# Halo transfers behind the loads of x, another order in the convolution's norm and in attention's opening

**Profiler page.** One profiled execution on the slowest core, in us unless ns is written; L12 is line 12 of the kernel. 1 busy time (PEld: TensorE's weight loads), 2 busy tenths in 40 slices (PEclk: granted clock), 3 DMA queues, 4 the chain that ended last, 5 costly groups with the idle time before them and its releaser, 6 DMA issues.

```text
span 1235.8 us, 26575 instructions; the slowest of 8 cores (1226.4 to 1235.8 us)
## 1 busy us (share of the span) xinstructions
PE 1076.5 (87%) x8973; PEld 590.6 (48%) x9082; DVE 684.5 (55%) x1184; ACT 742.5 (60%) x1199; POOL 352.4 (29%) x455
## 2 busy tenths in 40 slices
PE   2668859983588889989998998999999999999997
PEld 2446535782354545545555444444444444444443
DVE  3996434255345454454310897888888888822222
ACT  3666444264986688898998698555555555511111
POOL 3875322211025211332310221333343333300000
PEclk9879979996699899999999999999999999999999
DMA  9933141422111111111041585232223322222232
GB/s 242 200 123 105 4 89 25 74 55 34 13 14 14 13 11 25 39 31 32 19 112 29 157 233 132 48 56 52 52 51 61 68 53 34 65 72 103 103 125 96
DMA packets 92019, 88.52 MB, mean 72 GB/s; under 512 B 66320, under 2 KB 69392, under 8 KB 91628
## 3 DMA queue, kind: packets, MB, share of 16 engines
q1 hardware_dynamic: 81168, 64.58, 18.9%
q0 software_dynamic: 10720, 22.24, 11.2%
HBM read 86.84 MB, written 16.78 MB: 84 GB/s over the span
## 4 chain that ended last, share of the span: by engine, by line
PE 67%; DVE 9%; ACT 8%; issue 8%; SPq 3%; DMA 2%; POOL 1%; DVEq 0%; ACTq 0%; POOLq 0%
PE ps L1031 24%; PE ps L1055 12%; PE ps L945 9%; PE ps L970 6%; SPq L543 3%; PE ps L797 2%; ACT nT L1242 2%; ACT R L1150 2%; PE ps L907 2%; DMA win<-win 2%; PE ps L774 2%; PE ps L776 1%; ACT PT L1212 1%; PE ps L891 1%; PE ps L885 1%
## 5 line engine op out<-in xcount | busy, mean ns | idle before, releaser
L1212 ACT ACTIVATE PT<-ps 128x1024 bf16<-128x1024 f32 x320 | 296.1, 1036 | 43.4 <-PE ps L945 41.7
L1031 PE MATMUL ps<-nT,wup 128*128 128x512 bf16 x1374 | 306.2, 380 | 4.9 <-DVE acc L1537 2.9
L1031 PEld LDWEIGHTS ps<-nT,wup 128*128 128x128 bf16 x1408 | 135.2, 97 | 166.1 <-issue 5.6
L1264 ACT ACTIVATE acc<-ps,vecs 128x512 f32<-128x512 f32 x176 | 127.2, 774 | 136.6 <-PE ps L1031 136.6
L945 PE MATMUL ps<-QT,KT 96*128 96x512 bf16 (+6 forms) x672 | 192.5, 375 | 3.7 <-ACT PT L1212 0.9
L970 PEld LDWEIGHTS ps<-Vt,PT 128*128 128x128 bf16 (+1 forms) x2496 | 112.2, 98 | 100.0 <-issue 66.3
L1535 DVE SCALAR_TENSOR_TENSOR acc<-ps,vecs,acc 128x510 f32<-128x510 f32 x176 | 131.0, 744 | 43.0 <-ACT acc L1264 43.0
L970 PE MATMUL ps<-Vt,PT 128*128 128x65 bf16 (+1 forms) x2496 | 133.5, 195 | 23.8 <-ACT PT L1212 10.8
L732 POOL TENSOR_TENSOR actT<-sg,acc 128x510 bf16<-128x510 f32 x88 | 95.8, 1088 | 197.9 <-ACT sg L1271 189.1
L1055 PE MATMUL ps<-wdn,actT 128*128 128x512 bf16 x690 | 151.4, 379 | 0.7
L1537 DVE SCALAR_TENSOR_TENSOR acc<-ps,vecs,acc 128x510 f32<-128x510 f32 x176 | 131.7, 748 | 18.3
(11 more groups left out here) (173 smaller groups left out, 1410.5 us busy)
## 6 DMA issues: line engine op xcount, KB each, us to landing
xt<-xw SPq DMA_DIRECT2D x32, 512.0 KB, 4.2
wup<-wup POOLq DMA_DIRECT2D x22, 512.0 KB, 5.1
xt<-xp SPq DMA_DIRECT2D x16, 512.0 KB, 8.4
h_spill<-h SPq DMA_DIRECT2D x64, 128.0 KB, 2.3
h1r<-h_spill SPq DMA_DIRECT2D x16, 512.0 KB, 4.1
out<-outs SPq DMA_DIRECT2D x15, 512.0 KB, 2.9
wdn<-wdn POOLq DMA_DIRECT2D x22, 256.0 KB, 5.8
swT<-R SPq DMA_DIRECT2D x256, 8.0 KB, 1.8
```

What stands on the lines that cost most here:

```text
L1031: mm = e.matmul(ps[:, b0 + z, :], wups[j % 4][:, kc, z * 128:(z + 1) * 128], nT2[:, kc, k, 0:SEG], start=(kc == 0), stop=(kc == 7))
L1212: e.activation(PTs[g % 3][:nk, 0:w], ps[:nk, b0:b0 + 2, :].rearrange("p b c -> p (b c)")[:, 0:w], AF.Exp, scale=SCALE).then_inc(s_exp, 1)
L1264: e.activation(accs[m % 3][z][:], ps[:, up_bank(m) + z, :], AF.Identity, bias=vecs[:, V_FB + cc:V_FB + cc + 1], scale=vecs[:, V_FW + cc * ...
```

**Timings so far.**

| what | value |
|---|---|
| median of 3 executions | 1232.93 us (1232.85 to 1235.07) |
| profiled execution, its own time | 1237.63 us |
| its span on the slowest core | 1235.8 us (cores 1226.4 to 1235.8 us) |
| TensorE busy | 1076.5 us, 87% of the span |
| ScalarE busy | 742.5 us, 60% |
| VectorE busy | 684.5 us, 55% |
| GpSimd busy | 352.4 us, 29% |
| chain that ended last | TensorE 67%, VectorE 9%, ScalarE 8%, issue 8%, SyncE's queue 3%, DMA 2% |
| on the chain, line 543 (halo transfers) | 3% |
| granted TensorE clock, mean of the core | 0.953 |

**Computes.**

```python
n = rms_norm(h, mix_norm_g)                  # h: 16 meta tokens + 4096 frames, 1024 wide
z = n @ w_in
a, gate, c_q, c_kv, k_r = jnp.split(z, [512, 1024, 1408, 1664], axis=-1)

u = a * jax.nn.sigmoid(gate)
u = causal_depthwise_conv(u, conv_w, conv_b)             # width 31
u = jax.nn.silu(layer_norm(u, conv_ln_g, conv_ln_b))

q = rms_norm(c_q, q_norm_g) @ w_uq                       # 8 heads, 64 + 32 rotary
kv = rms_norm(c_kv, kv_norm_g) @ w_ukv                   # 8 heads, 64 keys + 64 values
o = block_causal_attention(qf, kf, v, chunk_id)          # chunks of 64, softmax

mix = jnp.concatenate([rms_norm(u, conv_out_g), rms_norm(o, attn_out_g)], axis=-1)
h = h + mix @ w_out
n2 = rms_norm(h, ffn_norm_g)
up = causal_depthwise_conv(n2 @ w_ffn_up, ffn_conv_w, ffn_conv_b)     # width 3
g, val = up[..., :2816], up[..., 2816:]
h = h + (jax.nn.silu(g) * val) @ w_ffn_down
```

**Patch.** Three things are changed. The 64 halo transfers are issued after all loads of x, and the wait for them is repeated ahead of the loads of the mask rows. In the convolution's norm the bf16 copies and squares get six rotating slots and a part of their own for the halo; GpSimd takes the squares of every second unit; sums, variance, centring and scaling stand at other places in the order, and the sums use bank 6 instead of 5. In attention's opening, the first pair's keys of stretches 1 to 3 are emptied by VectorE from bank 7, swish of stretch 2 stands before the first exponential and that of stretch 3 at group 5, and the `S` units move from head 1 to head 2.

```diff
@@ -175,8 +175,10 @@
...
     y1 = A.up("y1", [128, 16, 128])
-    ybf = A.up("ybf", [128, 16, 132], BF)
-    ysq = A.up("ysq", [128, 16, 132], BF)
+    ybf = A.up("ybf", [128, 6, 4, 128], BF)
+    ysq = A.up("ysq", [128, 6, 4, 128], BF)
+    ybh = A.up("ybh", [128, 16, 4], BF)
+    ysh = A.up("ysh", [128, 16, 4], BF)
     cstat = A.up("cstat", [128, 3, 132])
@@ -299,8 +301,17 @@
...
     CU = [(s, v) for s in range(3) for v in range(4)] + [(3, -1)] + [(3, v) for v in range(4)]
-    STAT_AFTER = {5: 0, 9: 1, 13: 2}
-    NORM_AFTER = {7: 0, 11: 1, 14: 2}
+    STAT_AFTER = {5: 0, 9: 1, 12: 2}
+    s_ysp = sem("conv_squared_pool")
+
+    def on_pool(x):
+        return CU[x][1] in (1, 3)
+
+    def squares(x, pool):
+        return sum(on_pool(y) == pool for y in range(x + 1))
+
+    def slot_free(s, v):
+        return (4 * s + v - 6) // 4 + 1
     s_pcv = sem("conv_product")
@@ -391,9 +402,11 @@
...
 
-    U3 = slot_supply(0, 0, 0, "act") + [key_unit(0, NPRE, "act"), value_unit(0, 4)]
-    for k in range(3):
-        U3 += spread(slot_units(0, k), slot_supply(0, 0, k + 1, "act"))
+    U3 = [key_unit(0, 0, "act"), query_unit(0, 0), key_unit(0, KOWN, "act"), value_unit(0, 0)]
+    U3 += spread(slot_units(0, 0), [key_unit(0, NPRE, "act"), value_unit(0, 5), value_unit(0, 4), key_unit(0, SEG, "dve"), query_unit(0, 1)])
+    U3 += [key_unit(0, KOWN + SEG, "dve"), value_unit(0, 1), value_unit(0, 6)]
+    for k in range(1, 3):
+        U3 += spread(slot_units(0, k), slot_supply(0, 0, k + 1, "dve"))
     U3 += spread(slot_units(0, 3), [query_unit(0, -1)] + [query_unit(1, k) for k in (0, 1, 2, 3, -1)])
@@ -409,8 +422,8 @@
...
         mixed += more[2 * max(len(supply), len(more)):]
-        if h == 1:
-            mixed = [y for i, x in enumerate(mixed) for y in ([("S", i // 4 - 1, None, None, "dve"), x] if i in (4, 8, 12, 16) else [x])]
+        if h == 2:
+            mixed = [y for i, x in enumerate(mixed) for y in ([("S", i // 3 - 1, None, None, "dve"), x] if i in (3, 6, 9, 12) else [x])]
         U3 += spread(attention_units(h), mixed)
@@ -535,13 +548,12 @@
...
                 e.dma_start(gq[:], gq_d.ap()).then_inc(s_gq, 16)
-            if b == 29:
-                e.wait_ge(s_glu, 4)
-                for f in range(4):
-                    for gm in range(4):
-                        for i in range(4):
-                            e.dma_start(R[f * 32:f * 32 + 32, 4 * i + gm, :, 0:8],
-                                        uTh[gm * 32:gm * 32 + 32, i, f * 32:f * 32 + 32].rearrange("c (s n) -> c s n", s=4)).then_inc(s_relh, 16)
+        e.wait_ge(s_glu, 4)
+        for f in range(4):
+            for gm in range(4):
+                for i in range(4):
+                    e.dma_start(R[f * 32:f * 32 + 32, 4 * i + gm, :, 0:8],
+                                uTh[gm * 32:gm * 32 + 32, i, f * 32:f * 32 + 32].rearrange("c (s n) -> c s n", s=4)).then_inc(s_relh, 16)
         for s in range(4):
@@ -549,6 +561,7 @@
...
             e.wait_ge(s, v)
+        e.wait_ge(s_relh, 16 * 64)
         for i in range(4):
@@ -650,13 +663,16 @@
...
         for x, (s, v) in enumerate(CU):
-            if s >= 1 and x != 13:
-                e.wait_ge(s_pstat, s)
+            if v >= 0 and 4 * s + v >= 6:
+                e.wait_ge(s_pstat, slot_free(s, v))
             e.wait_ge(s_y, x + 1)
             if v < 0:
-                e.tensor_copy(ybf[:, :, 128:132], ys[s][:, :, 128:132]).then_inc(s_ybf, 1)
+                e.tensor_copy(ybh[:], ys[s][:, :, 128:132]).then_inc(s_ybf, 1)
             else:
-                e.tensor_copy(ybf[:, 4 * v:4 * v + 4, 0:128], ys[s][:, 4 * v:4 * v + 4, 0:128]).then_inc(s_ybf, 1)
+                y = ys[s][:, 4 * v:4 * v + 4, 0:128]
+                e.tensor_copy(ybf[:, (4 * s + v) % 6, :, :], y).then_inc(s_ybf, 1)
+                if on_pool(x):
+                    e.tensor_tensor(ysq[:, (4 * s + v) % 6, :, :], y, y, ALU.mult).then_inc(s_ysp, 1)
         e.wait_ge(s_pcv, 17)
@@ -810,16 +826,19 @@
...
     def pe_stats(e, s):
-        w = 132 if s == 3 else 128
-        e.wait_ge(s_ybf, last_conv_unit(s) + 1)
-        e.wait_ge(s_ysq, last_conv_unit(s) + 1)
+        x = last_conv_unit(s)
+        e.wait_ge(s_ybf, x + 1)
+        e.wait_ge(s_ysq, squares(x, False))
+        e.wait_ge(s_ysp, squares(x, True))
         if s >= 1:
...
             e.wait_ge(s_var, 2 * s)
-        for g in range(16):
-            e.matmul(ps[:, 5, 0:w], phase_mean, ybf[:, g, 0:w], start=(g == 0), stop=(g == 15), skip_group_check=True)
-        for g in range(16):
-            mm = e.matmul(ps[:, 5, 256:256 + w], phase_mean, ysq[:, g, 0:w], start=False, stop=(g == 15), skip_group_check=True)
+        for (c0, full, halo) in ((0, ybf, ybh), (256, ysq, ysh)):
+            for g in range(16):
+                mm = e.matmul(ps[:, 6, c0:c0 + 128], phase_mean, full[:, (4 * s + g // 4) % 6, g % 4, :], start=(c0 == 0 and g == 0), stop=(g == 15), skip_group_check=True)
+            if s == 3:
+                for g in range(16):
+                    mm = e.matmul(ps[:, 6, c0 + 128:c0 + 132], phase_mean, halo[:, g, :], start=False, stop=(g == 15), skip_group_check=True)
         mm.then_inc(s_pstat, 1)
@@ -855,7 +874,7 @@
...
         e.wait_ge(s_w3, 16 * 7)
-        e.wait_ge(s_y, 17)
+        e.wait_ge(s_y, 16)
         e.wait_ge(s_glu, 20)
@@ -910,10 +929,8 @@
...
                 if gidx[u] == 0:
+                    e.wait_ge(s_y, 17)
                     pe_stats(e, 3)
-                if r % 3 == 2 and r < 6:
-                    e.wait_ge(s_m2a, 4)
-                    e.wait_ge(s_var, 8)
                 if r >= 3:
@@ -954,6 +971,8 @@
...
                     e.wait_ge(s_mem3, 2)
+                    e.wait_ge(s_m2a, 4)
+                    e.wait_ge(s_var, 8)
                 nv = needed_values(U3[u])
...
@@ -1157,35 +1176,31 @@
...
         e.wait_ge(s_vecs, 16)
-        for x in range(6):
-            act_square_unit(e, x)
+        act_square_unit(e, 0)
+        act_square_unit(e, 2)
+        act_square_unit(e, 4)
         act_moments(e, 0)
...
         act_root(e, 0)
-        act_square_unit(e, 7)
         act_swish(e, 0)
         act_square_unit(e, 8)
-        act_square_unit(e, 9)
         act_moments(e, 1)
...
         act_root(e, 1)
-        act_square_unit(e, 11)
         act_swish(e, 1)
         act_square_unit(e, 12)
+        act_moments(e, 2)
         act_square_unit(e, 13)
-        act_moments(e, 2)
-        act_square_unit(e, 14)
         act_root(e, 2)
         act_square_unit(e, 15)
-        act_square_unit(e, 16)
 
...
             if u in gidx and gidx[u] == 0:
+                act_swish(e, 2)
                 act_moments(e, 3)
                 act_root(e, 3)
-            if u in gidx and gidx[u] == 4:
-                act_swish(e, 2)
+            if u in gidx and gidx[u] == 5:
                 act_swish(e, 3)
@@ -1372,29 +1387,37 @@
...
         e.wait_ge(s_m2a, s + 1)
-        e.tensor_tensor(cstat[:, 1, 0:w], ps[:, 5, 256:256 + w], cstat[:, 1, 0:w], ALU.subtract).then_inc(s_var, 1)
+        e.tensor_tensor(cstat[:, 1, 0:w], ps[:, 6, 256:256 + w], cstat[:, 1, 0:w], ALU.subtract).then_inc(s_var, 1)
         e.wait_ge(s_var, 2 * s + 1)
...
 
-    def dve_norm(e, s):
+    def dve_centre(e, s):
         w = 132 if s == 3 else 128
...
             y = ys[s][:, 8 * hf:8 * hf + 8, 0:w]
+            if hf == 0:
+                e.wait_ge(s_ysq, squares(last_conv_unit(s), False))
+                e.wait_ge(s_ysp, squares(last_conv_unit(s), True))
+                e.wait_ge(s_ybf, last_conv_unit(s) + 1)
             e.tensor_tensor(y, y, cstat[:, 0, 0:w].unsqueeze(1).broadcast_to([128, 8, w]), ALU.subtract).then_inc(s_t1, 1)
-        e.wait_ge(s_rs, s + 1)
-        e.wait_ge(s_t1, 2 * s + 2)
-        for hf in range(2):
-            y = ys[s][:, 8 * hf:8 * hf + 8, 0:w]
-            e.tensor_tensor(y, y, cstat[:, 2, 0:w].unsqueeze(1).broadcast_to([128, 8, w]), ALU.mult).then_inc(s_t2, 1)
-        if s == 3:
-            yh = ys[s][:, :, 128:132]
-            e.wait_ge(s_t2, 8)
-            e.tensor_tensor(yh, yh, vecs[:, V_LG:V_LG + 16].unsqueeze(2).broadcast_to([128, 16, 4]), ALU.mult).then_inc(s_hz, 1)
-            e.wait_ge(s_hz, 1)
-            e.tensor_tensor(yh, yh, vecs[:, V_LB:V_LB + 16].unsqueeze(2).broadcast_to([128, 16, 4]), ALU.add).then_inc(s_hz, 1)
+
+    def dve_scale(e, s, hf):
+        w = 132 if s == 3 else 128
+        if hf == 0:
+            e.wait_ge(s_rs, s + 1)
+            e.wait_ge(s_t1, 2 * s + 2)
+        y = ys[s][:, 8 * hf:8 * hf + 8, 0:w]
+        e.tensor_tensor(y, y, cstat[:, 2, 0:w].unsqueeze(1).broadcast_to([128, 8, w]), ALU.mult).then_inc(s_t2, 1)
+
+    def dve_halo_gain(e):
+        yh = ys[3][:, :, 128:132]
+        e.wait_ge(s_t2, 8)
+        e.tensor_tensor(yh, yh, vecs[:, V_LG:V_LG + 16].unsqueeze(2).broadcast_to([128, 16, 4]), ALU.mult).then_inc(s_hz, 1)
+        e.wait_ge(s_hz, 1)
```

(33 more changed lines are left out.)

**Predicted.** Three bounds in turn: TensorE's stop behind halo transfers on SyncE's queue, the norm's loop through ScalarE, and full ScalarE in attention's opening. Gains of 19, 3 and 5 us sum to 27 us, less some rounding: 1207 us, between 1198 and 1218 us.

**Effect.** The kernel now needs 1.2% less time.

With the change the kernel takes 1218.86 us instead of 1232.89 us, 14.0 us less; the ratio is 0.9882 (95% interval 0.9863 to 0.9901). The forecast was 1207 us with a range from 1198 to 1218 us: the direction was right, the gain about half of what was forecast.

A forecast was written before the change was run, and what follows sets the result against it.

The forecast's parts named there:

- The halo: First stage: moving the 64 halo transfers behind all loads of x removes TensorE's 16.6 us stop; 19 us with half-clock matmuls.
- The phases: Convolution: the 64 phase transfers, following the halo transfers, cause TensorE waits of 0 to 5 us, mostly hidden behind the norm.
- The norm: Convolution's norm, a loop through ScalarE: halved squares shorten a turn by about 1 us, two VectorE scalings leave the path; 3 us.
- The opening of attention: Attention's start, where ScalarE is full: moving swish and key evictions takes 13 us off ScalarE, counted as a 5 us gain.
- six pairs go to VectorE: Attention's start: six pairs of key evictions, 1.18 us a pair, leave ScalarE; part of 13 us taken off it.
- moves into idle time: Attention's start: one swish, of the 12.41 us standing between exponentials, leaves ScalarE's busy stretch; part of 13 us.
- The sum: Whole kernel: gains of 27 us, less some rounding for late phases, giving 1207 us.

**Why the prediction was right in its direction and too high in its gain.**

**The cause of the measured gain** is the place of the halo transfers. With that move alone the kernel took 1219.1 us, 0.9882 of its time before, which is the ratio of the full change too; with everything but that move it took 1233.8 us, a ratio of 1.001. Before the change, 64 small transfers kept SyncE's queue for 45.65 us (the prediction's estimate was 41); the last four loads of x stood behind them, ScalarE waited 20.38 us, in program order, to square a block that had not come, and TensorE stood still for 16.60 us.

**The halo, forecast 19 us (16.6 us of that gap, the rest for products at half clock behind it): right.** The convolution starts 17.9 us earlier by the mean of the eight cores, and 17.5 us with the move alone. The phases, now issued later, were given 0 to 5 us of waits in the convolution and cost at most 0.9: its last product is still 17.0 us earlier.

**The norm, forecast 3 us: right in kind, too small.** By the norm's new order attention's first key product gains 6.4 us when the halo is left where it was (7.2 less the 0.8 us by which the convolution starts earlier there), and 6.5 us (24.4 less 17.9) in the full change. TensorE's wait at the end of the norm fell from 14.44 to 5.88 us in the profiled cores. Up to this station 22 us were forecast and 24.4 us gained. No run parts the halved squares from the scalings that left the path, so which of them was underrated is not shown.

**The opening of attention, forecast to gain 5 us: wrong, and this step failed.** The prediction counted 13 us of ScalarE's work taken away ("six pairs go to VectorE", one swish "moves into idle time") because ScalarE was full there, and took off some for the bank that keys, queries and values now share. In the event, of the 24.4 us gained at the first key product only 16.7 us were left when the first slot of attention ended (a slot is one stretch of queries in one head), and 14.0 us when the second did: a loss of 7.7 and then 10.4 us, where a gain of 5 was expected. ScalarE stopped being what the opening waits for. It idled 5.02, 2.11 and 7.20 us before three exponentials, because their scores stand in TensorE's program order behind products whose bank VectorE has yet to empty. The clock is not the cause. In the profiled core TensorE was granted 0.50 to 0.79 of its clock between 280 and 320 us, part of the time the lower of its two levels (1.2 GHz); but from the first key product to the end of the first slot it was busy 17.7 us before and 17.8 us after by the mean of the cores, while the stretch grew from 26.8 to 34.5 us. Work taken from an engine that has begun to wait brings nothing.

- The larger part of the first slot's loss is the wait of 5.02 us before the third exponential. By the mean of the cores the first exponential still comes 21.5 us earlier than before and the third 17.2 us. In this wait two values in bank 7 are not emptied until VectorE has centred and scaled stretch 3, and the third group's scores stand behind them. The wait is as long with the halo put back (where 6.4 us gained at the first exponential become 2.1 at the third), and it is gone with the old list of units, with the rest of the opening new or old. That kernel gains nothing by it, because there the first exponential itself comes late, 14.8 us earlier than before instead of 21.5: what the wait costs was not measured with the rest left alone, and whether it matters that VectorE empties the keys stays open.
- In the second slot swish of stretch 3 stood right behind the 7.20 us gap instead of in it. With that swish one group earlier the gap was gone, slot 2 ended 6.7 us earlier, and the kernel took 1214.6 us, 4 us less than the full change. This also shows that the order of ScalarE's instructions, not their sum, set slot 2's end.
- The rotary table for queries is a smaller part: VectorE waited 1.76 to 5.87 us for it on the eight cores after the change and on none before. A load in two parts, to let the first query start sooner, cut the mean wait only from 3.4 to 2.9 us; that kernel took 1215.4 us, 3 us less than the full change, but its slots end where the full change's do, so no run prices the wait. An estimate can be made from the kernel with the halo put back, in which VectorE did not wait for the table: there 5.9 us of the first key product's gain (7.2 to 1.3 us) were lost by the end of the first slot, against 7.7 us in the full change, so the table costs about 2 us.
- The root of stretch 3 now needs a load of ScalarE's function table, 1.28 us, since swish stands ahead of it. This lies on the way to the first exponential and was not taken apart.
- The old opening loses the norm's gain too: with the whole opening as before, the first slots ended where they end with the halo move alone. There about five of the gained microseconds go between the first key product and the first query, at which VectorE waited 4.6 us for the table by mean.

"ScalarE: Activation LUTs" of the Trainium skill, section "What ACT_TABLE_LOAD costs", gives about 1.28 us for the load and as much again for a drain. The trace agrees on the load and shows no drain in this place: with swish one group earlier an exponential ended at 296.67 us, the load began at 296.69 us and swish at 297.98 us. The measurement decides, and a switch of tables costs 1.3 us here.

**The move of the units that sum the convolution's squares** from head 1 to head 2 had no term in the prediction. By the mean of the cores the full change is 15.9 us ahead of before at the end of head 0, 20.9 us at the end of head 1 and 18.0 us at the end of head 2. With the whole opening as before the kernel is, on six cores, 16.9 us ahead at the end of head 0 and 18.5 us at the end of head 2, while the halo move alone falls from 17.0 to 15.9 us over the same heads; from the end of head 0 on, these two kernels differ only in this move. So it seems to be worth about 2 us; no run has it alone.

**The sum.** By the mean of the eight cores the terms were, forecast against measured: halo 19 and 17.9 us, norm 3 and 6.5 us, attention's opening 5 us gained and 8.5 us lost by the end of head 0, and 2.1 us that came back in heads 1 and 2, of which nothing was forecast. That leaves 18.0 us there, 17.7 us at attention's last slot and 16.9 us at the kernel's end, against terms of 27 us: the opening's miss of 13.5 us is larger than the whole shortfall of 9.3 us at the last slot, and the norm made up for some of it. These are single profiled executions; their slowest core fell by 19.0 us, and the median of the timed executions, which count the slowest core, by 14.0 us. The profiled execution before took 1237.63 us, 4.7 us more than that median, so differences of 3 us between the two accounts are not explained by any term.

**What to carry to other kernels.**

SyncE's queue issued its transfers in program order, and 64 of 2 KB each held it for 45.65 us: put transfers whose consumer is far away behind the loads that feed the engines now. Before work is moved off an engine that looks full, see what that engine will wait for once it is freed; when a gap opens, long work that is ready belongs in the gap, and one place off puts it on the path (here about 4 us). An earlier start is worth only what the next stage's inputs allow, so list the loads that were hidden by the old wait, and what stands ahead of them in the queues.

**What was not expected of the hardware.**

- A quarter of the bytes landed hardly sooner than all of them: the rotary table's load of 514 KB took 14.7 us from issue to landing in the profiled core after the change, and its first part of 128.5 KB, issued at the same point of the program, 12.5 us. "Perfetto Trace Analysis" of the Trainium skill, section "DMA Optimizations", says that smaller pieces may let some start sooner; here the gain was too small to use. The same 514 KB landed in 7.4 us when the halo transfers, and with them the convolution's end, lay as before.
- The packets in the traces show why. The loads of the mask rows (17 rows each) move one packet at a time, about three of 8 KB in a microsecond, long after they were issued: in the profiled core after the change from 245 to 272 us. Of the table's 64 rows 60 move between 261 and 264 us, and the last four at 272 us, behind the last mask row. A part of the table has 64 rows as well, and its last four stand behind the same mask rows. On every core of every kernel with the table in one load it landed 27.2 to 28.6 us after the last load of mask rows was issued, whenever the table itself was issued. No run moved the mask rows.
- The rotary table's wait differs from core to core in one execution, 1.76 to 5.87 us, though all cores run the same program: the last load of mask rows was issued at 240.9 us on the core with the shortest wait and at 246.3 us on the one with the longest.
